# GpSimd computes the low parts of six weight units during the first layer's recurrence, in place of VectorE

## The edit

Of the units 15, 18, 21, 24, 27 and 30 the subtraction is done by GpSimd. It starts as soon as ScalarE has written `w_hi` of the unit. VectorE, at the place where it did the subtraction, waits for GpSimd's result and writes one column of a small tile, which raises the same semaphore (`lo_ready`) in the same order. Nothing else is changed, and the same numbers are computed.

```diff
+POOL_UNITS = [15, 18, 21, 24, 27, 30]
...
+        pool_lo = sem("pool_lo")
...
             def split_lo(n, shift):
+                if n in POOL_UNITS and shift == 0:
+                    dve.wait_ge(pool_lo, POOL_UNITS.index(n) + 1)
+                    nc.vector.memset(tiny[:, 62:63], 0.0).then_inc(lo_ready, 1)
+                    return
                 dve.wait_ge(hi_ready, n + 1 + shift)
                 tt(w_lo[:, n % SPLIT, :], raw[:, n % RAW, :], w_hi[:, n % SPLIT, :].bitcast(F32),
                    ALU.subtract).then_inc(lo_ready, 1)
...
                 nc.gpsimd.tensor_tensor(skip_t, ...).then_inc(skip_ready, 1)
 
+                for n in POOL_UNITS if l == 0 else ():
+                    pool.wait_ge(hi_ready, n + 1)
+                    nc.gpsimd.tensor_tensor(w_lo[:, n % SPLIT, :], raw[:, n % RAW, :], w_hi[:, n % SPLIT, :].bitcast(F32),
+                                            ALU.subtract).then_inc(pool_lo, 1)
                 pool.wait_ge(y_summed, QUADS * (l + 1))
```

## What the kernel has to compute

```python
def hybrid_mixer(x, w_in, ...):
    proj = x @ w_in
    u_ssm = proj[..., :SSM_WIDTH]
    u_pool = proj[..., SSM_WIDTH:SSM_WIDTH + POOL_WIDTH]
    gates = jax.nn.sigmoid(proj[..., SSM_WIDTH + POOL_WIDTH:])
    g_ssm, g_pool = gates[..., :D_MODEL], gates[..., D_MODEL:]
    y_ssm = ssm_branch(u_ssm, ...) @ w_ssm_up      # h[t] = lam * h[t-1] + B u[t]; y = C h + d u; gelu; glu
    y_pool = pool_branch(u_pool, pool_w, pool_scale) @ w_pool_up
    return (g_ssm * y_ssm + g_pool * y_pool) @ w_out
```

## Baseline

| | |
|---|---|
| median of three runs | 1747.43 us (1746.51 to 1749.38) |
| the profiled execution's own time | 1749.35 us |
| its span in the profile | 1747.7 us |
| TensorE busy | 1706.1 us, 98% |
| VectorE busy | 1447.4 us, 83% |
| ScalarE busy | 1094.8 us, 63% |
| GpSimd busy | 149.1 us, 9% |
| DMA, bytes over the span | 280 GB/s |

### One profiled run, no edit

One profiled execution on the slowest core, in us unless ns is written; L12 is line 12 of the kernel. 1 busy time (PEld: TensorE's weight loads), 2 busy tenths in 40 slices (PEclk: granted clock), 3 DMA queues, 4 the chain that ended last, 5 costly groups with the idle time before them and its releaser, 6 DMA issues.

```text
span 1747.7 us, 24729 instructions
## 1 busy us (share of the span) xinstructions
PE 1706.1 (98%) x9698; PEld 1453.9 (83%) x9698; DVE 1447.4 (83%) x1672; ACT 1094.8 (63%) x1159; POOL 149.1 (9%) x205
## 2 busy tenths in 40 slices
PE   7998999999999999999999999999999999999997
PEld 7978898999899989778888888888888888888785
DVE  7997847684578785679989999898899899899897
ACT  5424344444343544467787777877877877877774
POOL 4000001980000000000000000000000000000100
PEclk9999999999999999999999999999999999999999
DMA  8545445665544555379999999999999999999995
GB/s 301 168 133 162 154 168 174 206 197 189 182 156 134 181 193 172 104 252 382 365 377 377 356 378 373 371 362 375 380 357 369 381 368 360 376 379 361 393 368 222
DMA packets 171644, 491.74 MB, mean 281 GB/s; under 512 B 15120, under 2 KB 17184, under 8 KB 171392
## 3 DMA queue, kind: packets, MB, share of 16 engines
q1 hardware_dynamic: 165488, 468.25, 74.1%
q0 software_dynamic: 5616, 19.73, 3.1%
q10 hardware_dynamic: 416, 2.10, 0.3%
HBM read 484.25 MB, written 5.77 MB: 280 GB/s over the span
## 4 chain that ended last, share of the span: by engine, by line
PE 87%; DVE 5%; ACT 1%; issue 1%; DMA 1%; DVEq 0%; ACTq 0%
PE ps L2013 35%; PE ps L2018 17%; PE ps L1630 6%; PE ps L1631 6%; PE ps L1635 6%; PE ps L1648 3%; PE ps L1649 3%; PE ps L1653 3%; PE ps L2003 1%; DVE w_lo L872 1%; PE ps L1863 1%; PE ps L1725 1%; PE ps L1841 1%; DVE tiny L1079 1%; DMA raw<-in_moe_w 1%
## 5 line engine op out<-in xcount | busy, mean ns | idle before, releaser
L872 DVE TENSOR_TENSOR w_lo<-raw,w_hi 128x1024 fp32r<-128x1024 f32 x886 | 1072.1, 1239 | 224.9 <-ACT w_hi L585 140.0
L804 ACT ACTIVATE w_hi<-raw 128x1024 fp32r<-128x1024 f32 x669 | 697.9, 1061 | 147.1 <-PE ps L2018 136.3
L2013 PE MATMUL ps<-w_hi,xe 128*128 128x512 f32 x1792 | 494.1, 397 | 0.4 <-ACT w_hi L804 0.4
L585 ACT ACTIVATE w_hi<-raw 128x1024 fp32r<-128x1024 f32 x217 | 228.9, 1059 | 278.3 <-PE ps L1635 171.9
L2013 PEld LDWEIGHTS ps<-w_hi,xe 128*128 128x128 f32 x1792 | 333.6, 188 | 78.8 <-ACT w_hi L804 1.2
L2018 PE MATMUL ps<-w_lo,xe 128*128 128x512 f32 x896 | 282.2, 396 | 0.3 <-DVE w_lo L872 0.2
L1630 PE MATMUL ps<-xs,w_hi 128*128 128x256 f32 x1024 | 257.7, 288 | 9.8 <-ACT w_hi L585 7.0
L1631 PE MATMUL ps<-xs,w_hi 128*128 128x256 f32 x1024 | 255.1, 286 | 0.0
L2013 PE MATMUL ps<-w_hi,het 128*128 128x512 f32 x896 | 248.7, 399 | 0.0
L1630 PEld LDWEIGHTS ps<-xs,w_hi 128*128 128x128 f32 x1024 | 199.4, 195 | 11.9 <-DVE xs L889 6.9
L2018 PEld LDWEIGHTS ps<-w_lo,xe 128*128 128x128 f32 x896 | 167.8, 188 | 42.8 <-DVE w_lo L872 2.6
(11 more groups left out here) (389 smaller groups left out, 1571.1 us busy)
## 6 DMA issues: line engine op xcount, KB each, us to landing
raw<-in_moe_w SPq DMA_DIRECT2D x675, 512.0 KB, 5.5
raw<-in_ffn_w SPq DMA_DIRECT2D x66, 512.0 KB, 4.3
raw<-in_w_in SPq DMA_DIRECT2D x48, 512.0 KB, 4.1
raw<-in_xa_wv SPq DMA_DIRECT2D x16, 512.0 KB, 3.7
raw<-in_xa_wk SPq DMA_DIRECT2D x16, 512.0 KB, 3.8
raw<-in_w_out SPq DMA_DIRECT2D x16, 512.0 KB, 4.1
raw<-in_xa_wq SPq DMA_DIRECT2D x16, 512.0 KB, 4.3
raw<-in_xa_wo SPq DMA_DIRECT2D x16, 512.0 KB, 5.7
```

What stands on the lines that cost most here:

```text
L585: nc.scalar.activation(w_hi[:, n % SPLIT, :], raw[:, n % RAW, :], ACT.Copy).then_inc(hi_ready, 1)
L804: nc.scalar.activation(w_hi[:, m % SPLIT, :], raw[:, m % RAW, :], ACT.Copy).then_inc(hi_ready, 1)
L872: tt(w_lo[:, n % SPLIT, :], raw[:, n % RAW, :], w_hi[:, n % SPLIT, :].bitcast(F32), ALU.subtract).then_inc(lo_ready, 1)
L2013: mm(ps[:, banks + h_, :], x(k0 + i), wh[:, i, 512 * h_:512 * h_ + 512], start=(first_ and i == 0 and x is x_hi), stop=False, skip_group_c ...
```

## A guess before measuring

The prediction took VectorE's chain in the recurrence as the bound: 6.3 us saved against 10 to 11.5 us lost to GpSimd, 4 to 5 us lost in sum, giving 1751.7 us, range 1747 to 1757 us.

## Timing with the edit

About level: a run takes 0.39% more time than it did.

| | before | after |
|---|---|---|
| median of the first timing | 1748.12 us (5 runs) | 1756.15 us (5 runs) |
| ratio, with its 95% interval | | 1.0039 [1.0021, 1.0058] |
| median of a second, later timing | 1750.44 us (22 runs) | 1754.45 us (11 runs) |
| ratio, with its 95% interval | | 1.0019 [1.0007, 1.0031] |
| span in the profile | 1747.7 us | 1751.9 us |

The kernel became slower by 0.2 to 0.4%. The two timings differ in size. The profiled executions are 4.2 us apart, a ratio of 1.0024, which lies in both intervals.

A forecast was written before the change was run, and what follows sets the result against it.

The forecast's parts named there:

- VectorE's chain sets the time of this stretch: From 60 to 110 us VectorE, busy 49.13 of 50 us, sets when the recurrence ends; TensorE hands any shift on.
- The main cause of the slowdown: In the recurrence, VectorE and GpSimd take turns: six GpSimd operations cost VectorE 10 to 11.5 us, against 6.3 us saved.
- Operations that read PSUM escape: VectorE operations that read PSUM may escape the contention with GpSimd, which takes off from the loss; no size given.
- VectorE would not have to wait for GpSimd's result: GpSimd's result is ready when VectorE comes to it, since ScalarE is mostly 3 us or more ahead.
- The waits at the join and at the rotation would both grow: TensorE's waits for VectorE, 1.8 us at the rotation and 3.6 us at the join, grow by the chain's loss.
- A lower granted clock after a longer wait: After TensorE's longer waits at join and rotation, a lower granted clock may add to the loss; no size given.
- The size: VectorE's chain loses 4 to 5 us; predicted time 1751.7 us, slower by over 0.2% with a chance of 0.58.

## Looking back

### Why the prediction was right in its sum and missed in two steps

The sum came out for a reason that was partly luck: one price too low and one count too high cancelled.

**VectorE's chain sets the time of this stretch: right.** The prediction held that in the recurrence of layer 0 whatever VectorE gains or loses reaches the end. With the six subtractions taken off VectorE and given to nobody the kernel was 5.8 us faster (ratio 0.9967); with six GpSimd subtractions added to the kernel before it was 10.9 us slower (ratio 1.0062). Both follow VectorE's own account: the first VectorE operation behind the recurrence's outputs came 4.7 us earlier in the one and 10.0 us later in the other, and VectorE's operations and its waits for ScalarE add up to 4.8 us gained and 9.5 us lost, with 0.5 us of the 10.0 lost ahead of the recurrence.

**The main cause of the slowdown: right, and a little under-sized.** While GpSimd reads SBUF, a VectorE operation that takes both its inputs from SBUF does not run at all, whatever its size. In the kernel after, five of the six GpSimd subtractions (2.4 us each, one of them 3.1) met such an operation and held it up by 2.05 to 2.20 us: 0.17 us became 2.28, and 1.22 us became 3.42. That is 10.7 us lost, against six subtractions of 1.14 us saved, 6.8 us, less some 0.4 us for the six small writes. The balance is 4.3 us lost; the profiled executions are 4.2 us apart. With the subtractions done by GpSimd beside VectorE's own, so that nothing was saved, VectorE lost 9.7 us in the same way. The prediction had put the loss at 1.7 to 1.9 us for each of six operations, 10 to 11.5 us: each one costs more, 2.05 to 2.20 us, and one fewer costs anything, so the sum came out the same by luck. The price of one had been worked out from a later stretch, in which VectorE loses 7.9 us beside some three and a half GpSimd operations and a memset; that memset had been charged with its whole 1.82 us. A GpSimd memset turned out to hold nothing up, and 7.9 us over three and a half operations would have been 2.3 us each.

The Trainium skill, in "SBUF — State Buffer", section "Who interferes with whom", states this rule: a VectorE instruction with two SBUF inputs contends with a GpSimd instruction that reads SBUF, and the port pair that the two engines share is an exclusive lock. This case's traces agree, with 2.28 us for an operation of 0.17 us. The same section says that a GpSimd operation that only writes SBUF does not contend with it, and the kernel in which GpSimd did six memsets of 0.95 us for the same six units, and VectorE all its subtractions, agrees: no VectorE operation became longer, and the ratio was 0.9991 [0.9977, 1.0006]. "GPSIMD Engine Reference", section "Elementwise — side-by-side cycle accounting", has 4497 ns for a `tensor_tensor` of 2048 elements, from which an estimate for 1024 is 2.25 us; the trace has 2.38 us for the one that began beside a PSUM read, 2.40 to 2.48 us for the four that had at most 0.3 us to wait for VectorE, and 3.11 us for the one that had 0.9 us to wait.

**Operations that read PSUM escape: right.** The prediction named it as something that takes off. The GpSimd subtraction at 84.65 us ran beside the first rotation, a step of the recurrence whose first three VectorE operations read one input from PSUM, and they took 1.22, 0.68 and 0.68 us, as they do alone. It is the one of the six that was free. When two GpSimd subtractions were tied to the start of the two rotations, one met its window and cost 0.4 us, while the other was kept waiting for its input by 0.7 us too long and cost 2.2 us; the kernel was then as fast as before (ratio 1.0 [0.9987, 1.0013]).

**VectorE would not have to wait for GpSimd's result: right.** At none of the six places where VectorE takes GpSimd's result over is a wait seen; GpSimd starts when ScalarE is done, and that was 7 to 13 us before VectorE came for the result. So the hand-over cost only the small writes, about 0.07 us each.

**The waits at the join and at the rotation would both grow: wrong in its form.** TensorE waits for VectorE at the rotation and at the join, the last step of each piece of the recurrence. Its wait for the first join grew from 0.8 to 5.2 us and a new one for the second join, 2.5 us, came up, but the wait for the rotation, 1.8 us, vanished. TensorE left the first join 4.7 us later than before (102.61 us for 97.93), while VectorE's next rotation began only 3.6 us later (110.47 us for 106.89), as one of the moved subtractions lies between the two. That alone would have left 0.7 us of the wait. TensorE also took 11.7 us from the join to the rotation, in place of 9.7 us, at a lower granted clock, and the rotation's PSUM reads had been over for 1.4 us when it came. The rotation's wait had been counted as if it did not depend on the join's.

**A lower granted clock after a longer wait: seen, but it took nothing further.** After the wait of 5.2 us the granted clock was 0.54 from 100 to 105 us and 0.78 from 105 to 110 us, in part at the level of 1.2 GHz; before, the fall came after the rotation's wait (0.50 from 110 to 115 us). The slower TensorE in there used up time that it would else have waited in for VectorE: VectorE's own account gives 4.3 us of the 4.4 us by which the end of the recurrence moved. With the subtractions taken off and given to nobody, TensorE's longest wait from 90 to 145 us was 0.9 us and the granted clock stayed 1.00 there; that this gained anything is not shown, for VectorE's account already gives the whole 4.7 us.

**The size.** The prediction's 4 to 5 us is what the chain measures, 4.3 us. Beyond that nothing is shown. The medians of the first timing are 8.0 us apart and those of the second 4.0 us, but the interval of the first, 1.0021 to 1.0058, holds 4.3 us as well (a ratio of 1.0025), so no second cause is needed. Single executions scatter by as much: what comes behind the recurrence took 1577 to 1580 us in the eight traces, whatever the kernel, and in the second trace of the changed kernel a sixth collision, of 0.8 us, came about, the recurrence began 0.3 us later, and its end came 5.6 us late instead of 4.4. Which operations happen to meet decides over one microsecond or so.

### What to carry to other kernels

In a stretch where VectorE has no idle time, a GpSimd subtraction that meets VectorE operations with both inputs in SBUF costs VectorE nearly the whole time for which GpSimd reads, here 2.1 us to save 1.14. Before such a change, list what VectorE runs at the moments at which GpSimd will start, and mark the operations with a PSUM input: those are the free places that the runs show, and the input of the moved work must be ready before they begin. That such a placement pays is not shown here: with two units placed so, one missed its window by 0.7 us and the kernel was as fast as before. GpSimd work that only writes, here memsets of 128x1024, held nothing up wherever it fell.

### What the runs showed of the hardware

- The time that a VectorE operation lost did not depend on that operation: 128x16 (0.17 us) lost 2.11 us, 128x1024 (1.22 us) lost 2.20 us. The delay is as long as what is left of the GpSimd operation, not a share of the speed: the GpSimd subtraction that began at 51.85 us ended at 54.27 us, and the held-up 128x16 operation at 54.31 us.
- Scans block as other two-input operations do: eight scans of 128x128, 2.77 us undisturbed, took 4.95, 4.94 and 4.75 us with one GpSimd subtraction beside them.
- The blocking goes both ways. GpSimd's own operation took 2.38 us when it began beside a PSUM read, and up to 3.18 us when a VectorE operation with two SBUF inputs was under way; that one had 0.9 us to go.
